# Moving the down products of the chunk ahead of a pair behind the pair's block products

## What was changed

On TensorE, the down products of the chunk ahead of a pair move from behind the fifth block product to behind the seventh, and the transpose of the pair's first chunk moves from between the sixth and the seventh block product into the middle of these down products. On ScalarE the copy of the transposed hidden values (its high part) moves behind the last two SiLUs. On VectorE the split of the down rows of the chunk ahead moves behind the low part of the seventh block, and the low part of the transposed hidden values moves behind the last multiply of the pair's second chunk. All instructions stay; their order changes.

```diff
--- before.py
+++ after.py
@@ -1079,16 +1079,22 @@
                     product(second, *of_sides(3), own, 0)
                     pe.wait_ge(s_kept, kept + 3)
                     product(first, *of_sides(2), other, 1)
-                    down(Chunk(0, j - 1), e, j - 1).then_inc(s_bused, 1)
                     pe.wait_ge(s_blocklo, done + 6)
                     product(third, *of_tile(0, 1), own, 1, True)
-                    turn(c)
                     pe.wait_ge(s_blocklo, done + 7)
                     pe.wait_ge(s_kept, kept + 4)
                     product(first, *of_tile(1, 1), other, 0)
                     pe.sem_inc(s_pp, 4)
                     n["blocklo"] += 7
                     n["kept"] += 4
+                    before = Chunk(0, j - 1)
+                    enter(before)
+                    for kk in range(2):
+                        for tt in range(TT):
+                            mm = part(before, kk, tt, e, j - 1)
+                        if kk == 0:
+                            turn(c)
+                    mm.then_inc(s_bused, 1)
                     down(c, e, j).then_inc(s_bused, 1)
                     turn(c.next(), True)
 
@@ -1930,7 +1936,6 @@
                     joined_silu(kept_7, 1, 2, True)
                     act.wait_ge(s_bused, c.at(bu0 - 1))
                     hi_rows(c, hi_c if (b0 - 1 + j) % 2 else hi_b)
-                    hi_hidden(c)
                     act.wait_ge(s_product, n["product"] + 6)
                     act.sem_inc(s_ahalf, 2)
                     act.sem_inc(s_ahi, 2)
@@ -1942,6 +1947,7 @@
                     n["sums"] += 4
                     n["product"] += 7
                     n["joined"] += 3
+                    hi_hidden(c)
                     hi_next(c, 1)
                     rows_then_hidden(behind)
                     for p in range(2):
@@ -2703,7 +2709,6 @@
                     turned(before)
                     block_low(other, 1, block_of(raw_a, own, 0), 3)
                     block_low(own, 0, block_of(raw_a, own, 1), 5, True)
-                    lo_b_rows(before)
                     sum_in(block_of(raw_a, other, 0), block_of(raw_a, other, 0), block_of(raw_a, other, 1))
                     dve.wait_ge(s_product, n["product"] + 4)
                     dve.wait_ge(s_kept, n["kept"] + 3)
@@ -2714,8 +2719,8 @@
                     nc.vector.tensor_tensor(kept_7, kept_7, kept_5, ALU.add).then_inc(s_joined, 1)
                     joined_hidden(kept_7, 1, rows[:, 1, FCH:2 * FCH], 2 * j + 2, True)
                     block_low(other, 0, block_of(raw_a, other, 0), 7, True)
+                    lo_b_rows(before)
                     lo_b_rows(c)
-                    turned(c)
                     dve.wait_ge(s_product, n["product"] + 6)
                     nc.vector.tensor_tensor(kept_1, tp[:, (g0 + j + 1) % 2, :], kept_1, ALU.add).then_inc(s_joined, 1)
                     joined_hidden(kept_1, 0, pT[:, 0, 0, :], 2 * j + 3, False)
@@ -2731,6 +2736,7 @@
                     else:
                         ins = nc.vector.tensor_tensor(o, s, u, ALU.mult)
                     ins.then_inc(s_ppv, 1)
+                    turned(c)
                     lo_next(c, 1)
                     lo_b_rows(behind)
                     turned(behind)
```

## The program it belongs to

```python
def swiglu(x, wg, wu, wd):
    return (jax.nn.silu(x @ wg) * (x @ wu)) @ wd

def swiglu_2(x, w_gu, w_down):
    gate, up = jnp.split(x @ w_gu, 2, axis=-1)
    return (jax.nn.silu(gate) * up) @ w_down
```

## Baseline

| what | before |
|---|---|
| time, median of 3 runs | 2483.22 us (2481.38 to 2486.09) |
| profiled execution | 2481.52 us, span 2479.7 us |
| granted TensorE clock, mean | 0.999 of full speed |
| PE (TensorE matmul) busy | 2436.1 us, 98% |
| DVE (VectorE) busy | 1983.7 us, 80% |
| ACT (ScalarE) busy | 1489.1 us, 60% |

### One profiled run, no edit

The page is one execution under the profiler, slowest core; times in us unless marked ns, Lnnn a source line. Parts: engine busy times, 40 slices in busy tenths (PEclk is TensorE's granted clock), DMA queues, the critical chain, the costliest instruction groups (busy, mean ns, idle before and its releaser), DMA issues. The chain is left out here.

```text
span 2479.7 us, 31677 instructions
## 1 busy us (share of the span) xinstructions
PE 2436.1 (98%) x11709; PEld 2000.7 (81%) x11709; DVE 1983.7 (80%) x1916; ACT 1489.1 (60%) x1614; POOL 256.5 (10%) x319
## 2 busy tenths in 40 slices
PE   9999999999999999999999999999999999999998
PEld 7778777888888888888788788778888878887887
DVE  5887758899989999989788666789769866778975
ACT  5565555777777777777555455456555555554653
POOL 3100022000000000000115112010010510300000
PEclk9999999999999999999999999999999999999999
DMA  8445454999999999999657444355455754435452
GB/s 279 170 170 204 187 159 150 381 374 375 367 375 355 378 373 363 366 370 349 237 200 242 179 154 166 119 209 202 187 206 192 245 193 174 158 145 193 164 204 102
DMA packets 89655, 596.04 MB, mean 240 GB/s; under 512 B 11648, under 2 KB 11792, under 8 KB 22080
## 3 DMA queue, kind: packets, MB, share of 16 engines
q1 hardware_dynamic: 77760, 558.99, 59.3%
q0 software_dynamic: 11776, 35.43, 5.3%
HBM read 588.09 MB, written 6.29 MB: 240 GB/s over the span
## 5 line engine op out<-in xcount | busy, mean ns | idle before, releaser
L2569 DVE TENSOR_TENSOR lo_a<-raw_a,hi_a 128x2048 fp32r<-128x2048 f32 x242 | 553.1, 2291 | 74.1 <-ACT hi_a L1828 73.6
L718 PE MATMUL pp<-hi_a,uT_hi 128*128 128x512 f32 (+1 forms) x1204 | 482.1, 400 | 6.3 <-DVE lo_a L2569 1.8
L1828 ACT ACTIVATE hi_a<-raw_a 128x2048 fp32r<-128x2048 f32 x242 | 460.4, 1911 | 13.6 <-DMA raw_a<-in_moe_gu 11.7
L720 PE MATMUL pp<-hi_a,uT_lo 128*128 128x512 f32 (+1 forms) x1204 | 467.4, 388 | 0.0
L719 PE MATMUL pp<-lo_a,uT_hi 128*128 128x512 f32 (+1 forms) x1204 | 465.8, 387 | 0.0
L718 PEld LDWEIGHTS pp<-hi_a,uT_hi 128*128 128x128 f32 x1204 | 226.4, 188 | 53.7 <-DVE lo_a L2476 4.5
L720 PEld LDWEIGHTS pp<-hi_a,uT_lo 128*128 128x128 f32 x1204 | 226.0, 188 | 48.5
L719 PEld LDWEIGHTS pp<-lo_a,uT_hi 128*128 128x128 f32 x1204 | 226.8, 188 | 41.4
L1849 ACT ACTIVATE hi_b<-raw_b 128x2048 fp32r<-128x2048 f32 x115 | 220.3, 1916 | 41.4 <-PE acc L1029 38.5
L2608 DVE TENSOR_TENSOR lo_c<-raw_b,hi_b 128x2048 fp32r<-128x2048 f32 x87 | 199.3, 2290 | 9.9 <-ACT hi_b L1849 9.3
L1767 ACT ACTIVATE hi_a<-raw_a 128x2048 fp32r<-128x2048 f32 (+1 forms) x104 | 190.9, 1875 | 22.8 <-PE pp L720 13.8
(11 more groups left out here) (377 smaller groups left out, 4349.7 us busy)
## 6 DMA issues: line engine op xcount, KB each, us to landing
raw_a<-in_moe_gu SPq DMA_DIRECT2D x176, 1024.0 KB, 6.6
raw_b<-in_moe_wd SPq DMA_DIRECT2D x88, 1024.0 KB, 6.7
raw_a<-in_ffn_w_gu SPq DMA_DIRECT2D x88, 1024.0 KB, 7.0
raw_a<-in_w_in SPq DMA_DIRECT2D x70, 1024.0 KB, 6.9
raw_b<-in_ffn_w_down SPq DMA_DIRECT2D x44, 1024.0 KB, 5.0
raw_a<-in_ffn_gu SPq DMA_DIRECT2D x22, 1024.0 KB, 6.9
raw_a<-in_w_out SPq DMA_DIRECT2D x16, 1024.0 KB, 5.8
raw_a<-in_w_branch SPq DMA_DIRECT2D x12, 1024.0 KB, 6.3
```

Of the source, the lines that this page charges most:

```text
L718: nc.tensor.matmul(out_ap, l_hi, r_hi, start=start, stop=False, skip_group_check=True)
L720: return nc.tensor.matmul(out_ap, l_lo, r_hi, start=False, stop=stop, skip_group_check=True)
L1828: nc.scalar.activation(hi_a[:, slot, cs], raw_a[:, slot, cs], ACT.Copy) \
L2569: ins = nc.vector.tensor_tensor(lo_a[:, slot, cs], raw_a[:, slot, cs], hi_a[:, slot, cs].bitcast(F32), ALU.subtract)
```

## Expected

TensorE was taken to bound the kernel where the change acts. Waits of 3.8 us a pair, two pairs in each of five dense feed-forwards, made 38 us: 2521 us against 2483 us, range 2506 to 2536.

## Timing with the edit

New time over old: 1.0192, so slower.

The kernel after takes 2530.18 us (median of 4 runs, 2527.39 to 2532.91) beside 2482.3 us for the kernel before on the same chip: a ratio of 1.0192, 95% interval 1.0177 to 1.0206, so 48 us slower. Forecast were 2521 us, 38 us slower.

What follows compares the result with a forecast made beforehand.

Steps and rivals of the forecast that it cites:

- TensorE ran without a gap in the pair: Where the change acts, TensorE's matmuls follow each other without a gap: a block product of 12 matmuls takes 2.72 us.
- no work is taken from it: No TensorE time is removed: the same 84 block matmuls and 48 down matmuls remain; only 5.44 us of cover moves.
- A wait of 0.6 us before the sixth product: Sixth block product wants to start at 2352.19; its low part, behind a join needing the fourth product, ends near 2352.8.
- A wait of 2.1 us before the seventh product: Seventh product wants its block at 2355.6; VectorE's chain moves up only about 1 us, its low part ending near 2357.7.
- A wait of 1.1 us before the second down products: Hidden split, behind a 2.28 us weight low part and the last output multiply, ends near 2367.3; wanted at 2366.3.
- The sum of 3.8 us a pair: The three waits in a pair (0.6, 2.1 and 1.1 us) summed; two pairs in each of five feed-forwards make 38 us.
- the later load: A load released later should be covered by the next chunk's 48 gate and up matmuls, 10.9 us.

## Review

### Why the prediction was right in sign and mechanism, and where it was short

Forecast were 38 us more, and the kernel took 48 us more. The main cause: the down products of the chunk ahead were 5.44 us of TensorE work that VectorE needed in order to get two weight low parts ready. With them moved behind the seventh block product, TensorE reaches the sixth and seventh products and the second down products before VectorE has made their operands. In the first pair of the last feed-forward the same matmuls, from the end of the fifth block product to the down products of the pair's first chunk (the second down products), took 14.63 us instead of 11.38, with waits of 0.42, 1.73 and 0.8 us. With the low part of the seventh block formed over 16 of its 1024 columns only, which cut VectorE's row from 2.29 to 0.18 us, and with TensorE's order untouched, the kernel got 17 us faster.

Point by point:

- That TensorE ran without a gap in the pair, and that no work is taken from it, so that the order can only cost: right. The order changed, the count of matmuls did not, and the difference is lost time of TensorE.
- A wait of 0.6 us before the sixth product: 0.42 us measured. VectorE's add ahead of its low part did wait for the fourth product, as read.
- A wait of 2.1 us before the seventh product: 1.73 us measured. It is bound by VectorE's work and not by the place of one instruction: with that low part moved ahead of the multiplies and the add, the wait before the seventh product closed, the moved down products waited 1.1 us each time for the split of their down rows, and the time was the same within its interval (ratio to the kernel before 1.0188, with the change alone 1.0192).
- A wait of 1.1 us before the second down products, from the low part of the hidden values (hidden split) standing behind the low part of a half of the next weights: 0.8 us measured. With the hidden split taken ahead of that weight low part, the wait was gone in all pairs and the kernel 11 us faster.
- The sum of 3.8 us a pair: 3.4 us. In the last feed-forward, from VectorE's low part over the first weight sum of the first pair, a row that each pair has once, to that of the second, it took 64.95 us instead of 61.55. Ten pairs make 34 us, not 38.
- The step that failed is the one that put the later load at nothing. The gate and up products of the next chunk, 10.9 us, were to cover it. They do in the first feed-forward and in the second one of each layer. In the two feed-forwards that open the layers of the second block they do not: from pair to pair these grew by 9.3 us (63.31 to 72.61) and 10.6 us (62.62 to 73.19), so 13 us beyond the 3.4 us each. This is most of what the measured 48 us have above the 34. That the waits in the pairs were put 4 us too high hid a part of this miss, which is luck.

The two rows on VectorE that give 63.31 us in the first of these two, before the change:

```profile
1258.44 2.28 DVE L2615 TENSOR_TENSOR lo_a<-whole_a,hi_a 128x2048 fp32r<-128x2048 f32 x1
...
1321.75 2.61 DVE L2615 TENSOR_TENSOR lo_a<-whole_a,hi_a 128x2048 fp32r<-128x2048 f32 x1
```

and those that give 72.61 us after it, with a row of GpSimd that is read further on:

```profile
1265.86 2.28 DVE L2621 TENSOR_TENSOR lo_a<-whole_a,hi_a 128x2048 fp32r<-128x2048 f32 x1
...
1338.47 3.87 DVE L2621 TENSOR_TENSOR lo_a<-whole_a,hi_a 128x2048 fp32r<-128x2048 f32 x1
...
1338.88 1.29 POOL L3673 TENSOR_TENSOR bias<-bias,mask 128x512 f32<-128x512 f32 x1
```

How the load comes late is read from the queue of this feed-forward, here before the change (start, duration of issuing, load):

```profile
1279.24 0.33 SPq L622 DMA_DIRECT2D raw_b<-in_ffn_w_down  x1
1280.08 11.27 SPq L596 DMA_DIRECT2D raw_a<-in_ffn_w_gu  x4
...
1298.26 0.81 SPq L596 DMA_DIRECT2D raw_a<-in_ffn_w_gu  x2
```

and after it:

```profile
1295.06 0.33 SPq L622 DMA_DIRECT2D raw_b<-in_ffn_w_down  x1
1295.43 3.36 SPq L596 DMA_DIRECT2D raw_a<-in_ffn_w_gu  x4
...
1315.17 0.81 SPq L596 DMA_DIRECT2D raw_a<-in_ffn_w_gu  x2
```

Counted from the first pair's low part over the weight sum, the down rows were asked for 20.8 us later before and 29.2 us later after, since the queue waits for the moved down products, which still read that memory (it waited 18.8 us there, and a matmul of the down products ended the wait). The gate and up weights stand behind them in the queue: 21.6 us became 29.6 us, though their own memory was free earlier; issued ahead of the down rows they went out 20.3 us behind the low part. ScalarE then waits for both, its rows after the change (in brackets the idle time and what ended it):

```profile
1301.21 1.92 ACT L1855 ACTIVATE x_hi<-raw_b 128x2048 fp32r<-128x2048 f32 x1 [6.52 <-DMA raw_b<-in_ffn_w_down]
...
1308.69 3.72 ACT L1834 ACTIVATE hi_a<-raw_a 128x2048 fp32r<-128x2048 f32 x2 [5.08 <-DMA raw_a<-in_ffn_w_gu]
```

The copy of the gate and up weights starts at 1308.69, 13 us after their issue; in the last feed-forward it was 2420.59 - 2411.17 = 9.4 us, so here the loads also took longer. VectorE falls behind, the next load goes out 49.3 us behind the pair's low part instead of 39.8 (1315.17 for 1298.26), and the transposes ahead of the second pair wait for VectorE's multiply, TensorE's rows after:

```profile
1338.61 1.12 PE L984 MATMUL tp<-ident,rows 128*128 128x128 f32 x4 [3.66 <-DVE rows L2588]
...
1339.95 0.63 PE L719 MATMUL pp<-lo_a,uT_hi 128*128 128x512 f32 x1
1340.38 0.63 PE L720 MATMUL pp<-hi_a,uT_lo 128*128 128x512 f32 x1
```

With the gate and up weights issued ahead of the down rows this wait fell from 3.7 to 0.4 us. From pair to pair the two feed-forwards then took 69.34 and 67.82 us, so 8.6 of the 13 us were back there, and the kernel was 6.5 us faster, a gain at the edge of the noise. Waits for low parts and splits stayed in the second pairs of these two, also when the short low part, the earlier hidden split and the new order of loads were put together (15 us above the kernel before).

What else the trace shows there: these two feed-forwards are those in which GpSimd builds bias tables, by many small transfers and an add for each table, before as after. VectorE's rows are longer there at times: the low part at 1338.47 took 3.87 us where it takes 2.28 elsewhere, with an add of GpSimd at 1338.88. Eleven rows or pairs of rows of VectorE in these two feed-forwards are longer in this way, 13 us together, and each overlaps such an add (not every row that overlaps one is longer). Before the change they were 12 us too long, and TensorE waited only once in these pairs, 0.8 us. Now it shows in the waits: in the second pair the sixth product waited 1.20 us for a low part that took 3.22 us, where it waits 0.27 us elsewhere. Whether the adds make VectorE slower, and whether the small transfers make the loads slower, was not tried.

### What to carry to other kernels

Work that can be moved freely in one engine's list may be the cover under which another engine catches up: before moving it, walk the other engine's list from the last common point and see when each operand would be ready. A wait that closes when one instruction is moved ahead can come back one step further on, and only taking work away, or giving time back, tells whether the engine is short of time or only badly ordered. Moving the last reader of a buffer also moves every load that waits behind that buffer's load in the same queue.

### What the runs showed of the hardware

A wait of TensorE cost more than its idle time. Behind the wait of 3.7 us the granted clock fell; windows of the trace of the kernel after (busy us and instructions by engine, granted clock as a share of full speed, DMA share, GB/s):

```profile
1330.00:1338.00 8.00, 4.94 (x22) 3.75 (x20) 7.97 (x4) 4.39 (x4) 5.59 (x9) 1.00 0.54 144
1338.00:1342.00 4.00, 3.39 (x10) 2.88 (x11) 4.00 (x3) 2.31 (x2) 2.89 (x4) 0.57 0.71 199
1342.00:1350.00 8.00, 6.97 (x31) 5.44 (x29) 8.00 (x5) 5.80 (x6) 5.49 (x6) 1.00 0.30 53
```

From 1338 to 1342 us the mean granted clock was 0.57, and matmuls start 0.43 us apart (1339.95, 1340.38) where they start 0.227 us apart at full speed. That is the lower of the two levels, 1.2 GHz, for some microseconds; TensorE had been idle for 3.7 us just before. Such matmuls also follow, about 1 us later, on a wait of 2.0 us at 2003.03. In the whole trace there are 25 of them, all in the second pairs of the two feed-forwards that open the layers of the second block, and they cost some 5 us; before the change there were none. The Trainium skill, page "TensorE: Matmul & The Clock Gate", section "Wait — 56ns, not 53.3ns?", gives 426.7 ns from start to start at 512 columns for the lower level, which the trace meets, and 215.7 ns for the full one, where the trace has 227 ns and the measurement decides. Even at full speed the second matmul behind a short wait started 0.34 us after the first (2397.21, then 2397.55) instead of 0.227, so each of the three waits of a pair cost about 0.1 us more than its length.
